# A two-layer hybrid backbone: the context's experts end in four parts between the next rows' dots, and inverse roots take fewer steps

### What is the reference?

```python
def layer_norm(x, g, b):
    ...
    return ((xf - mu) * lax.rsqrt(var + EPS) * g + b).astype(x.dtype)

def rms_norm(x, g):
    ...
    return (xf * lax.rsqrt(jnp.mean(xf * xf, axis=-1, keepdims=True) + EPS) * g).astype(x.dtype)

def peer_ffn(h, wq, keys, u, v):
    B, T, D = h.shape
    N = B * T
    x = h.reshape(N, D)
    q = (x @ wq).reshape(N, PEER_HEADS, 2, PEER_QDIM // 2)
    s = jnp.einsum('nhpd,hpkd->nhpk', q, keys).astype(F32)
    s1, i1 = lax.top_k(s[:, :, 0], PEER_TOPK)
    s2, i2 = lax.top_k(s[:, :, 1], PEER_TOPK)
    ...
    gate = jax.nn.softmax(best, axis=-1).reshape(N, PEER_HEADS * PEER_TOPK).astype(h.dtype)
    def one(args):
        xb, eb, gb = args
        a = jax.nn.gelu(jnp.einsum('nkd,nd->nk', u[eb], xb), approximate=False)
        return jnp.einsum('nk,nkd->nd', gb * a, v[eb])
    ...

def trunk_layer(x, mod, lp, layer_idx, ctx):
    sh1, sc1, g1, sh2, sc2, g2 = jnp.split(mod, 6, axis=-1)
    h = x * (1.0 + sc1) + sh1
    (aq, ak, av, bu, bv, cq, ck, cv, co, cg, dq, dk, dv, gates) = jnp.split(h @ lp['w_in'], IN_SPLIT_POINTS, axis=-1)
    aq = rms_norm(aq.reshape(B, T, A_HEADS, A_HEAD_DIM), lp['attn_qk_gain'][0])
    ...
    y = merge_branches((ya, yb, yc, yd), gates, lp['w_branch'], lp['w_out'])
    x = layer_norm(ALPHA * x + g1 * y, lp['ln_g'][0], lp['ln_b'][0])
    h2 = x * (1.0 + sc2) + sh2
    f = peer_ffn(h2, lp['peer_wq'], lp['peer_keys'], lp['peer_u'], lp['peer_v'])
    x = layer_norm(ALPHA * x + g2 * f, lp['ln_g'][1], lp['ln_b'][1])
    return x, new_state
```

### What does the change do?

ends(s) becomes four segments instead of three: its statistics and each of its two passes over x stand in parts of their own. In stages 0 and 2, 18 segments of the next stage's dots (36 rows) now stand around it instead of 8 (16 rows): 8 ahead of the first part, three ahead of each of the other three, one behind the last. The planner is told that step ("A", s, 0) of the latents' attention comes after segment ("u", s - 1, 0, 16); before it there was no such bound. inv_sqrt computes its first guess in one instruction instead of two. The head norms fold their 1/d into the squaring, and the latents' two tiles go through them together, as do the tiles of the norm of bv. The normalizers' scales of the two layer norms are kept in places of their own.

```diff
--- before.py
+++ after.py
@@ -211,6 +211,7 @@
 PICK_STEPS = 10
 STEP = 2
 STEPS = PICKS // STEP
+ENDS = 4
 LEAD = 48 // STEP
 
 
@@ -288,7 +289,8 @@
     if kind == "g":
         return ((0.2, 0.0, 0.9, 0.0, 0.0), (0.0, 0.8, 0.0, 0.0, 0.0))[seg[3]]
     assert kind == "f"
-    return ((0.0, 0.7, 0.0, 0.0, 0.7), (2.6, 8.4, 0.0, 0.0, 9.0), (3.4, 2.8, 0.0, 0.0, 4.0))[seg[3]]
+    return ((0.0, 0.7, 0.0, 0.0, 0.7), (2.6, 4.2, 0.0, 0.0, 5.0), (1.7, 5.6, 0.0, 0.0, 5.6),
+            (1.7, 1.4, 0.0, 0.0, 2.0))[seg[3]]
 
 
 
@@ -363,14 +365,16 @@
             c += [("f", s, t, 0)]
             for i in range(STEPS - LEAD, STEPS):
                 c += [("u", s, t + 1, i)]
-                c += {STEPS - LEAD + 1: [("f", s, t, 1)], STEPS - LEAD + 5: [("f", s, t, 2)]}.get(i, [])
+                c += {STEPS - LEAD + 1: [("f", s, t, 1)], STEPS - LEAD + 4: [("f", s, t, 2)],
+                      STEPS - LEAD + 7: [("f", s, t, 3)]}.get(i, [])
         else:
-            c += [("v", s, t, i) for i in range(STEPS)] + [("f", s, t, i) for i in range(3)]
+            c += [("v", s, t, i) for i in range(STEPS)] + [("f", s, t, i) for i in range(ENDS)]
     return c
 
 
 
-ROWS_BEFORE_END = {0: 8, 1: 3, 2: 8}
+ROWS_BEFORE_END = {0: 18, 1: 3, 2: 18}
+ROWS_IN_END = (3, 3, 3, 1)
 
 
 def all_expert_segments():
@@ -379,9 +383,16 @@
     for s in range(STAGES):
         some = expert_segments(s)
         n = ROWS_BEFORE_END.get(s, 0)
-        c += some[ROWS_BEFORE_END.get(s - 1, 0):len(some) - 3]
-        c += expert_segments(s + 1)[:n] if n else []
-        c += some[len(some) - 3:]
+        c += some[ROWS_BEFORE_END.get(s - 1, 0):len(some) - ENDS]
+        ahead, ends = expert_segments(s + 1)[:n] if n else [], some[len(some) - ENDS:]
+        if s % 2 == 0:
+
+            at = [n - sum(ROWS_IN_END[k:]) for k in range(ENDS)]
+            for k in range(ENDS):
+                c += ahead[at[k - 1] if k else 0:at[k]] + [ends[k]]
+            c += ahead[at[-1]:]
+        else:
+            c += ahead + ends
     return c
 
 
@@ -412,10 +423,11 @@
         out["v", s, t0, 0] = [("q", s, tiles(s)[-1], 3)]
         if s % 2:
             out['u', s - 1, 0, 12] = [('prep', s)]
+            out["A", s, 0] = [("u", s - 1, 0, 16)]
             out["A", s, FILL_FROM] = [("pick", s - 1, 0, last_step)]
         if s >= 2:
             for t in tiles(s):
-                out["x", s, t] = [("f", s - 2, t, 2)] + ([("pick", s - 1, 1, last_step)] if t == 0 else [])
+                out["x", s, t] = [("f", s - 2, t, ENDS - 1)] + ([("pick", s - 1, 1, last_step)] if t == 0 else [])
         if s:
             last = tiles(s - 1)[-1]
             out["out", s, 0, t0] = [("pick", s - 1, last, last_step)]
@@ -609,8 +621,8 @@
         return [("coefT", s, t)] + [("vsum", s, t, hf) for hf in range(2)]
     if kind == "f" and seg[3] == 1:
         return [("turn", s, t)] + [("bc", s, t, "g2", hf) for hf in range(2)]
-    if kind == "f" and seg[3] == 2:
-        return [("bc", s, t, name, hf) for name in ("ln_g1", "ln_b1") for hf in range(2)]
+    if kind == "f" and seg[3] >= 2:
+        return [("bc", s, t, ("ln_g1", "ln_b1")[seg[3] - 2], hf) for hf in range(2)]
     return []
 
 
@@ -888,6 +900,7 @@
         dn = small[:, 460:468].rearrange("p (k h) -> p k h", k=2)
         zero4 = small[:, 468:472]
         newton = small[:, 472:488]
+        norm_scale = small[:, 488:490]
         gmax = small[:, 504:512]
 
 
@@ -1424,8 +1437,8 @@
                     done(last, "turn", s, t)
                     for hf in range(2):
                         row_spread(s, t, "g2", hf)
-                    yield "f", s, t, 2
-                    for name in ("ln_g1", "ln_b1"):
+                    for k, name in enumerate(("ln_g1", "ln_b1")):
+                        yield "f", s, t, 2 + k
                         for hf in range(2):
                             row_spread(s, t, name, hf)
 
@@ -1869,14 +1882,13 @@
                 steps[0] += 1
                 v.wait_ge(sem("vec_steps"), steps[0])
 
-            def inv_sqrt(n, src):
-
-
-
-                a, y, d = ms[:, 0:n], rs[:, 0:n], newton[:, 0:n]
+            def inv_sqrt(n, src, to=None):
+
+
+
+                a, y, d = ms[:, 0:n], rs[:, 0:n] if to is None else to, newton[:, 0:n]
                 step(v.tensor_scalar(a, src, EPS, None, ALU.add))
-                step(v.tensor_copy(y, a.bitcast(u32)))
-                step(v.tensor_scalar(y.bitcast(u32), y, -0.5, 1597463007.0, ALU.mult, ALU.add))
+                step(v.tensor_scalar(y.bitcast(u32), a.bitcast(u32), -0.5, 1597463007.0, ALU.mult, ALU.add))
                 for _ in range(3):
                     step(v.scalar_tensor_tensor(out=d, in0=y, scalar=-0.5, in1=a, op0=ALU.mult, op1=ALU.mult))
                     step(v.tensor_tensor(d, d, y, ALU.mult))
@@ -1901,19 +1913,19 @@
             def rms_heads(src, n, d):
 
                 s3 = src.rearrange("p (n d) -> p n d", n=n)
-                step(v.tensor_tensor(tmp[:, 0:n * d], src, src, ALU.mult))
-                step(v.tensor_reduce(ms[:, 0:n], tmp[:, 0:n * d].rearrange("p (n d) -> p n d", n=n), X, ALU.add))
-                step(v.tensor_scalar(ms[:, 0:n], ms[:, 0:n], 1.0 / d, None, ALU.mult))
+                squares = work[:, 1024:1024 + n * d]
+                step(v.scalar_tensor_tensor(out=squares, in0=src, scalar=1.0 / d, in1=src, op0=ALU.mult, op1=ALU.mult))
+                step(v.tensor_reduce(ms[:, 0:n], squares.rearrange("p (n d) -> p n d", n=n), X, ALU.add))
                 inv_sqrt(n, ms[:, 0:n])
                 step(v.tensor_tensor(s3, s3, bc(rs[:, 0:n], [P, n, d], 2), ALU.mult))
 
-            def standardize(xt):
+            def statistics(xt, to):
 
                 for i in range(2):
                     last = v.bn_stats(stats[:, i, :], xt[:, i * 512:(i + 1) * 512])
                 step(last)
                 step(v.bn_aggr(aggr[:, 0, :], stats[:, 0:2, :].rearrange("p a s -> p (a s)")))
-                inv_sqrt(1, aggr[:, 0, 1:2])
+                inv_sqrt(1, aggr[:, 0, 1:2], to)
 
             def centred(s, t, name):
 
@@ -1923,12 +1935,12 @@
                     empties(v, v.scalar_tensor_tensor(out=x[:, t, cols], in0=x[:, t, cols], scalar=aggr[:, 0, 0:1],
                                                       in1=src, op0=ALU.subtract, op1=ALU.mult), "bc", s, t, name, hf)
 
-            def shifted(s, t, name):
+            def shifted(s, t, name, scale):
 
                 for hf in range(2):
                     cols = slice(hf * 512, (hf + 1) * 512)
                     src = wait_filled(v, "bc", s, t, name, hf)
-                    empties(v, v.scalar_tensor_tensor(out=x[:, t, cols], in0=x[:, t, cols], scalar=rs[:, 0:1],
+                    empties(v, v.scalar_tensor_tensor(out=x[:, t, cols], in0=x[:, t, cols], scalar=scale,
                                                       in1=src, op0=ALU.mult, op1=ALU.add), "bc", s, t, name, hf)
 
             def residual(s, t, out, name, hf):
@@ -2087,12 +2099,13 @@
                 for t in ts:
                     wait_emptied(v, "proj", s, 0, t)
                     wait_emptied(v, "proj", s, 1, t)
-                    q2 = o.aq[:, local(t), :]
-                    rms_heads(q2, AH, AD)
-                    q3 = q2.rearrange("p (n d) -> p n d", n=AH)
-                    step(v.tensor_tensor(q3, q3, bc(gains[:, 0, :], [P, AH, AD], 1), ALU.mult))
+                q_all = o.aq.rearrange("p t d -> p (t d)")
+                rms_heads(q_all, nt * AH, AD)
+                q3 = q_all.rearrange("p (n d) -> p n d", n=nt * AH)
+                step(v.tensor_tensor(q3, q3, bc(gains[:, 0, :], [P, nt * AH, AD], 1), ALU.mult))
+                for t in ts:
                     if t:
-                        rope(q2, AH, t - 1)
+                        rope(o.aq[:, local(t), :], AH, t - 1)
                     v.sem_inc(sem("qa_ready"), 1)
                 yield "p", s, 4
                 for t in ts:
@@ -2220,13 +2233,17 @@
                         if seg[0] == "vn":
                             yield seg
                             for t in ts:
-                                bv = o.bv[:, local(t), :]
                                 for b in (LAST_OF["bv"] - 1, LAST_OF["bv"]):
                                     wait_emptied(v, "proj", s, b, t)
-                                step(v.bn_stats(stats[:, 0, :], bv))
-                                step(v.bn_aggr(aggr[:, 0, :], stats[:, 0, :]))
-                                inv_sqrt(1, aggr[:, 0, 1:2])
-                                step(v.tensor_scalar(bv, bv, aggr[:, 0, 0:1], rs[:, 0:1], ALU.subtract, ALU.mult))
+                                last = v.bn_stats(stats[:, local(t), :], o.bv[:, local(t), :])
+                            step(last)
+                            for t in ts:
+                                last = v.bn_aggr(aggr[:, local(t), :], stats[:, local(t), :])
+                            step(last)
+                            inv_sqrt(nt, aggr[:, 0:nt, 1])
```

(21 more changed lines are left out.)

### Where does the old version spend its time?

One profiled execution on the slowest core, in us unless ns is written; L12 is line 12 of the kernel. 1 busy time (PEld: TensorE's weight loads), 2 busy tenths in 40 slices (PEclk: granted clock), 3 DMA queues, 4 the chain that ended last, 5 costly groups with the idle time before them and its releaser, 6 DMA issues.

```text
span 3359.2 us, 40236 instructions
## 1 busy us (share of the span) xinstructions
PE 2549.8 (76%) x14508; PEld 1606.8 (48%) x14508; DVE 1849.1 (55%) x4814; ACT 484.7 (14%) x1282; POOL 1655.8 (49%) x1540
## 2 busy tenths in 40 slices
PE   8998799689987877787653879958998742666187
PEld 6797567468665767633010128646866540000011
DVE  1332878843185566563469237884318688645701
ACT  2422222321100222110000001232110010000000
POOL 0000247532443444355777763763244377777775
PEclk9999889799998988987666989979999875866599
DMA  9866899888998998889999987988899899999997
GB/s 355 294 235 239 347 393 396 304 320 346 401 367 329 391 401 315 323 334 379 381 360 401 409 324 266 398 302 316 346 410 374 339 387 370 408 409 408 347 409 312
DMA packets 280561, 1187.84 MB, mean 354 GB/s; under 512 B 33144, under 2 KB 36248, under 8 KB 235308
## 3 DMA queue, kind: packets, MB, share of 16 engines
q0 software_dynamic: 221184, 805.40, 62.2%
q1 hardware_dynamic: 51576, 369.79, 28.1%
q10 hardware_dynamic: 7604, 10.08, 0.9%
HBM read 1181.18 MB, written 3.94 MB: 353 GB/s over the span
## 4 chain that ended last, share of the span: by engine, by line
PE 38%; POOL 23%; DVE 14%; DMA 13%; issue 10%; ACT 2%; ACTq 0%; DVEq 0%; SPq 0%; POOLq 0%
POOL rows L2484 23%; PE bank L1088 9%; DMA rows<-in_peer_u,picked 7%; PE bank L1065 7%; PE bank L1361 4%; DMA rows<-in_peer_v,picked 4%; PE bank L1091 4%; DVE rows L2415 4%; PE bank L1403 4%; PE bank L1335 3%; DMA ring<-in_blocks 1%; PE bank L1012 1%; PE bank L1022 1%; PE bank L1054 1%; PE bank L1368 1%
## 5 line engine op out<-in xcount | busy, mean ns | idle before, releaser
L2484 POOL DMA_INDIRECT rows<-in_peer_u,picked x768 | 899.6, 1171 | 1024.1 <-DVE picked L2415 430.8
L2415 DVE CUSTOM_DVE_ANT_0 rows<-rows,h 128x1024 f32<-128x1024 f32 x768 | 921.5, 1224 | 510.1 <-DMA rows<-in_peer_u,picked 493.9
L2484 POOL DMA_INDIRECT rows<-in_peer_v,picked x768 | 756.0, 984 | 652.4 <-PE bank L1403 437.0
L1403 PE MATMUL bank<-rows,spread 128*32 128x512 f32 x3072 | 772.6, 691 | 256.3 <-DMA rows<-in_peer_v,picked 237.3
L1403 PEld LDWEIGHTS bank<-rows,spread 128*32 128x32 f32 x3072 | 107.0, 115 | 837.1 <-DMA rows<-in_peer_v,picked 687.5
L1065 PE MATMUL bank<-ring,hT 128*128 128x256 f32 x1920 | 464.2, 401 | 12.7 <-ACT hT L1499 8.9
L1065 PEld LDWEIGHTS bank<-ring,hT 128*128 128x128 f32 x1920 | 382.8, 203 | 74.1 <-ACT hT L1499 9.8
L1088 PE MATMUL bank<-hT,ring 128*128 128x128 f32 x2944 | 380.9, 285 | 22.4 <-issue 17.6
L1088 PEld LDWEIGHTS bank<-hT,ring 128*128 128x128 f32 x2944 | 359.2, 199 | 80.0 <-issue 79.0
L2052 DVE TENSOR_TENSOR arena<-bank,arena 128x128 f32<-128x128 f32 x192 | 55.9, 291 | 347.7 <-ACT arena L1557 340.8
L1463 ACT COPY arena<-bank 128x256 f32<-128x256 f32 (+2 forms) x326 | 129.3, 397 | 637.7 <-PE bank L1065 239.4
(11 more groups left out here) (253 smaller groups left out, 2241.7 us busy)
## 6 DMA issues: line engine op xcount, KB each, us to landing
ring<-in_blocks SPq DMA_DIRECT2D x326, 1024.0 KB, 8.5
rows<-in_blocks SPq DMA_DIRECT2D x22, 1024.0 KB, 7.7
rows<-in_peer_u,picked POOLq DMA_INDIRECT x768, 7.5
rows<-in_peer_v,picked POOLq DMA_INDIRECT x768, 7.4
arena<-in_keys ACTq DMA_DIRECT2D x4, 1024.0 KB, 10.0
out<-x SPq DMA_DIRECT2D x3, 512.0 KB, 7.6
states<-in_states ACTq DMA_DIRECT2D x2, 520.0 KB, 7.6
x<-in_x_sample SPq DMA_DIRECT2D x1, 1024.0 KB, 20.3
```

What stands on the lines that cost most here:

```text
L1403: last = pe.matmul(bank[EXPERT_BANKS[hf]][at:at + 32, :], spread_w[:, w0:w0 + 32], r[:, hf * 512:(hf + 1) * 512], start=c == 0, stop=c == 31)
L2415: row_used(v.tensor_tensor_reduce(out=r, in0=r, in1=h2[:, local(t), :], scale=1.0, scalar=0.0, op0=ALU.mult, op1=ALU.add, accum_out=act2[: ...
L2484: g.indirect_dma_start(row[m % ROWS], None, flat[kind], bass.IndirectOffsetOnAxis(ap=at, axis=0))\
```

### How fast was the old version?

| | before |
|---|---|
| median of 3 runs | 3362.27 us (3359.34 to 3369.07) |
| the profiled execution | 3360.96 us, span 3359.2 us |
| PE busy | 2549.8 us (76%) |
| DVE busy | 1849.1 us (55%) |
| POOL busy | 1655.8 us (49%) |
| ACT busy | 484.7 us (14%) |
| DMA | 1187.84 MB, mean 354 GB/s |
| chain that ended last | PE 38%, POOL 23%, DVE 14%, DMA 13%, issue 10% |

### What was predicted before the run?

The prediction took the kernel to be bound, where the change acts, by instruction order: VectorE's queue frees the row buffers GpSimd's gathers need. Terms 16 + 4 + 4 = 24 us gave 3338 us, 3308 to 3368 us for 8 in 10.

### Faster or slower?

New time over old: 0.9921, so faster.

| | before | after |
|---|---|---|
| median of 6 runs | 3362.79 us (3357.5 to 3369.07) | 3330.11 us (3318.69 to 3342.28) |
| ratio, 95% interval | | 0.9921 (0.9893 to 0.9949) |
| the profiled execution, span | 3359.2 us | 3316.9 us |
| DVE busy | 1849.1 us | 1823.9 us |
| POOL waiting for a dot of VectorE | 457.4 us, longest 27.5 | 391.6 us, longest 19.9 |

The kernel is faster by 0.8%, some 27 to 33 us. Runs of the kernel after spread over 24 us, and the profiled one is the fastest of its six, so its 42 us over the profile before overstate the gain.

What follows compares the result with a forecast made beforehand.

Steps and rivals of the forecast that it cites:

- dots between the parts of the context's end: Context's end, both layers: gather stops of some 24 us shrink to 4 to 9 us; half counted, 2 x 8 = 16 us.
- dots ahead of the latents' attention: Latents' attention, where gathers stand 27.50 us: more dots before its first step let gathers start sooner; 2 us a layer, 4 us.
- the shorter roots: Inverse roots and latents' norms: some 20 us of VectorE saved, mostly beside TensorE's work; 4 us counted.
- the fear that dots hold the attention back: Latents' attention: dots ahead of its first step hold attention back, so only 2 us a layer was counted.
- The way to a slower kernel that I named: Context's end: 34 rows ahead delay the next context stage, plan worse elsewhere; ten or more us per layer, 3380 us.
- The other half of that forecast: Context's end: 34 rows instead of 16 ahead of its last part hold back the next context stage, which needs that end.

### Why the time came out as predicted, and where the sum was wrong

The forecast was 3338 us, faster by 24 us: 16 us from dots between the parts of the context's end, 4 us from dots ahead of the latents' attention, 4 us from the shorter roots. Measured were 3330.1 us against 3362.8, a ratio of 0.9921. The direction is right and the sum is near; its division is not, and that the total fits is in part luck: the new order was counted at 20 us and brings about 15, the roots were counted at 4 and bring about 12. The forecast range, 3308 to 3368 us, is so wide that it holds the time before the change as well.

**The main cause.** Two things make the gain: VectorE's shorter inverse roots, and an order in which it does dots where it stood or held the gathers up. The shorter roots alone take the kernel to 3343.5 us where the kernel before takes 3354.6 (ratio 0.9963, interval 0.9942 to 0.9984), about 12 us, or 5 to 20. The new order alone, with the old roots, has 3340.7 against 3357.7 (0.9956, 0.9935 to 0.9976), about 15 us, or 8 to 22; 12 and 15 make the 27 us of the ratio 0.9921. The order has two parts, the dots between the parts of the end and the bound that sets ten more rows' dots ahead of the latents' attention, and its gain needs both. With the shorter roots in all of them, the roots alone have a ratio of 0.9963, with the bound added 0.9978, with the new ends added 0.9987, and only with both 0.9921. The intervals of the first three overlap, so whether either part alone costs something stays open; that neither alone gives the gain is clear, as the intervals of both (0.9959 to 0.9996 and 0.9968 to 1.0006) lie wholly above that of the full change (0.9893 to 0.9949).

**The roots were mis-sized, 4 us for about 12.** I took them at 20 us of VectorE and counted a fifth, as most would lie beside TensorE's work. VectorE lost 25 us (1849.1 to 1823.9), and about half of it shows. Some of their chains stand right ahead of handovers: with the shorter roots alone TensorE's waits for the normalized x fell from 23.6 to 20.2 us and those for the normed differential attention from 15.6 to 12.2 us. That these waits and the dots behind the same chains make up the 12 us is argued and not shown; other waits moved by more, both ways.

**The dots between the parts did about what I said to the gathers, but are no term by themselves.** The forecast was that a stop of 24 us becomes 4 to 9 us, and that half of what is won, 8 us a layer, shows. The longest stops at the two ends became 10.8 and 11.05 us. With the bound in place the new ends are worth about what was counted: without them the stop is 23.5 us again and the kernel takes 3347.4 us, with them 3330.1. But with the ends in and the bound out, the time is 3355.4 us, no better than the 3343.5 us of the roots alone, although the stop of 24 us was gone there as well: it became stops of 17.5 and 9.1 us further on. The step that failed is to count the end by itself: the new parts have partners in TensorE's queue, and a bad place for one part opens another wait. Nor does time won by the gathers all stay. In the profile after the change they are 39.8 us ahead when the rows of v of the latents' first tile begin, and then stand 33.05 us for TensorE; 24.3 us of the lead are left at the start of layer two.

**The bound was sized at 4 us; taking it out costs about 22 to 25 us.** The forecast laid the stop of 27.5 us at the latents' attention to the projections' norms. Part of it was another wait: VectorE stood for TensorE's first scores, 6.3 us in layer one and 13.7 of 24.63 us in layer two, and in the kernels with the shorter roots and without the bound about 15 to 16 us in each. The bound fills that wait with dots. In layer two the 32 gathers around it take 91.5 to 93.3 us in the profiles of the four kernels that have the bound, and 107.2 to 108.4 us in the four that have not; up to 7 us of these 15 are given back in the next 224 gathers. In layer one the first 32 gathers take 108.0 to 113.2 us with the bound and 122.4 to 123.9 without, and nearly all of that is given back by gather 256 (513.7 to 520.9 us for the next 224, against 500.8 to 504.9): there the fear that dots hold the attention back was right. Without the new ends a kernel with the bound is no faster than the roots alone (3347.4 and 3343.5 us); in its profile TensorE's wait for VectorE to take a half of the experts' sums out is 14.9 us at each end, where it is 6.6 and 6.1 us with the roots alone.

The second effect of the bound nobody would read from its name: it shifts the planner's clocks, so that the last part of the context's end comes ahead of the latents' query projections, and merges of the branches, which are work for TensorE, stand between the parts. The end of layer two, gathers 1024 to 1152, takes 257.5 us in the profile without the bound and 241.4 with it. When the last part alone was set ahead of the projections, without the bound, that stretch took 241.8 us, VectorE's stand of 10.26 us went to 0.43 and 1.03, and the time fell from 3355.4 to 3343.3 us (ratios 0.9987 and 0.9959, whose intervals overlap). So in the profiles with and without the bound 16 us of the difference lie at the attention of layer two and 16 us at the end of layer two. TensorE's stand of 15.3 us before the output projection (3.9 us after the change) was still 15.0 us when the last part had been set ahead, in a stretch as short as after the change; why it costs nothing there stays open.

**The way to a slower kernel that I named exists.** It was the plan coming out worse elsewhere. With the 36 rows in one block ahead of the four parts the kernel took 3368.3 us against 3357.7: the gathers stopped for 29.4 us and TensorE stood 18.7 us before the output projection (3.9 us after the change). The other half of that forecast, that the extra dots hold the next context stage back, did not come: its first projections start at 1138.5 us after the change and at 1141.4 before.

In the kernel without the bound VectorE did not pass over the blocked part, although dots stood behind it. The Trainium skill, page "Perfetto Trace Analysis", section "Tensor Engine Instruction (MATMUL, LD_WEIGHTS)", calls ACT, DVE and GPSIMD "strict FIFO"; the trace agrees, with the 10.26 us in which VectorE waited for TensorE while GpSimd stood for want of a free row buffer (9.09 us).

### What carries over to other kernels?

When one engine's queue feeds a buffer ring and also does long blocks of other work, cut the block and put the feeding work between the pieces; then look at each piece's partner on the other engines, as one piece behind a 9 us projection held VectorE for 10.26 us here. When a queue reaches a step that must wait for another engine, give it feeding work to do first. When a planner orders the queues, every constraint moves all of them: compare the planned order around the change before giving a constraint the credit for its own words. Many small steps taken out of one engine, though it is busy 55% of the time, counted for about half of their sum here (12 of 25 us, with an interval from 5 to 20), not for a fifth.

### What did the runs show of the hardware?

The steps of the roots cost nearly the same whatever they hold: the three that are repeated have means of 159 to 160 ns at 128x1, 166 ns at 128x8 and 174 to 175 ns at 128x16, where a product of 128x512 takes 692 ns. So two tiles in one chain cost hardly more than one. The Trainium skill, page "VectorE: DVE Perf Modes", section "The TRN2 errata — SBUF-src ops pay a fixed extra latency per instruction", gives (N+151)/0.96 ns for an fp32 tensor_tensor add of N elements, measured there at 512 and 2048; an estimate by that formula for one element is 158 ns. The trace agrees, with 159 ns in the mean of the tensor_tensor products of 128x1.

Runs of one kernel vary by more than some of these effects: ten of the roots alone lie between 3332.0 and 3357.3 us. A single profile carries a difference of 10 us only where a named wait shows it, or where the profiles of several kernels agree.
